# Keys turned to channels by transposing DMAs instead of matmuls with the identity

**Profiler page.** How to read it: one execution, slowest core, us unless ns; L and a number is a source line. 1 busy time by engine, 2 the same in 40 slices (tenths; PEclk the granted TensorE clock), 3 DMA queues, 4 the chain that set the end, 5 groups by cost and what they waited for, 6 DMA issues and landing times.

```text
span 1957.5 us, 22821 instructions; the slowest of 8 cores (1950.5 to 1957.5 us)
## 1 busy us (share of the span) xinstructions
PE 1836.3 (94%) x9332; PEld 881.2 (45%) x9332; DVE 420.2 (21%) x812; ACT 329.6 (17%) x667; POOL 121.4 (6%) x147
## 2 busy tenths in 40 slices
PE   2559999889999999999999999999999999999998
PEld 2324544554444444443554444444444444444443
DVE  2313110332452121214562000000000010001024
ACT  4002111653210011111442000000000000001010
POOL 1000000100000000000010000000000000000000
PEclk9669999899999999999999999999999999999999
DMA  9999699866987777776769478766776655646857
GB/s 240 171 170 190 113 174 163 135 105 101 151 137 123 126 127 128 116 134 130 172 158 123 54 75 86 72 73 73 85 83 62 80 65 81 87 74 104 111 110 265
DMA packets 157943, 236.23 MB, mean 121 GB/s; under 512 B 7888, under 2 KB 120592, under 8 KB 153232
## 3 DMA queue, kind: packets, MB, share of 16 engines
q0 software_dynamic: 146080, 181.15, 66.1%
q1 hardware_dynamic: 10608, 45.22, 7.4%
q10 hardware_dynamic: 1152, 8.39, 1.1%
HBM read 394.89 MB, written 21.00 MB: 212 GB/s over the span
## 4 chain that ended last, share of the span: by engine, by line
PE 85%; DMA 10%; DVE 2%; issue 1%; ACT 0%; SPq 0%; DVEq 0%; ACTq 0%; POOLq 0%
PE bank L609 63%; PE bank L920 12%; DMA big<-w_ada 5%; PE bank L610 5%; DMA big<-x1s 1%; PE bank L590 1%; PE bank L602 1%; PE bank L777 1%; DMA big<-xin 1%; DMA ys<-big 1%; PE bank L662 1%; DMA big<-w_down 1%; DMA big<-w_o 1%; DMA x1s<-big 1%; PE bank L875 1%
## 5 line engine op out<-in xcount | busy, mean ns | idle before, releaser
L609 PE MATMUL bank<-big 128*128 128x512 bf16 x5818 | 1318.0, 378 | 9.3 <-DVE big L1387 4.5
L609 PEld LDWEIGHTS bank<-big 128*128 128x128 bf16 x5818 | 569.1, 98 | 684.7 <-issue 25.8
L920 PE MATMUL bank<-big 128*128 128x512 bf16 x1408 | 304.2, 379 | 2.8 <-DMA big<-w_down 1.6
L920 PEld LDWEIGHTS bank<-big 128*128 128x128 bf16 x1408 | 137.6, 98 | 169.4 <-issue 3.7
L1426 DVE TENSOR_TENSOR big<-bank,big 128x512 bf16<-128x512 f32 x88 | 60.8, 692 | 544.1 <-PE bank L610 538.3
L610 PE MATMUL bank<-big 128*128 128x512 bf16 x422 | 159.1, 377 | 0.0
L1102 ACT ACTIVATE big<-bank 128x512 f32<-128x512 f32 x88 | 52.5, 597 | 545.5 <-PE bank L610 545.5
L1057 ACT ACTIVATE big<-bank 128x512 bf16<-128x512 f32 x64 | 38.2, 597 | 292.2 <-PE bank L610 292.2
L1126 DVE COPY big<-bank 128x512 f32<-128x512 f32 x24 | 16.6, 691 | 269.8 <-PE bank L590 269.6
L1438 DVE TENSOR_TENSOR big<-bank,big 128x512 f32<-128x512 f32 x32 | 22.1, 690 | 239.5 <-ACT big L1109 231.1
L590 PE MATMUL bank<-big 128*32 128x512 bf16 x384 | 31.1, 453 | 35.1 <-DMA big<-w_ada 35.1
(11 more groups left out here) (138 smaller groups left out, 797.8 us busy)
## 6 DMA issues: line engine op xcount, KB each, us to landing
big<-w_ada POOLq DMA_DIRECT2D x24, 2048.0 KB, 18.3
big<-w_in POOLq DMA_DIRECT2D x18, 2048.0 KB, 27.3
big<-w_gate POOLq DMA_DIRECT2D x22, 1024.0 KB, 15.8
big<-w_up POOLq DMA_DIRECT2D x22, 1024.0 KB, 20.8
big<-w_down POOLq DMA_DIRECT2D x14, 1408.0 KB, 14.0
big<-xin SPq DMA_DIRECT2D x18, 1024.0 KB, 11.8
x1s<-big ACTq DMA_DIRECT2D x8, 1024.0 KB, 5.0
big<-x1s SPq DMA_DIRECT2D x8, 1024.0 KB, 12.2
```

The source lines that it names most:

```text
L609: T.matmul(ps, lhsT=lhs(k), rhs=rhs(k), start=(k == 0), stop=False)
L920: mm = T.matmul(ps[:, :], lhsT=actT[t // 4][:, k0 + k, (t % 4) * 128:(t % 4 + 1) * 128], rhs=w[:, k, :], start=(kk == 0 and k == 0), stop= ...
```

**Old kernel.**

| what | value |
|---|---|
| median of 3 runs | 1963.34 us (1958.58 to 2171.06) |
| profiled execution's own time | 1958.56 us |
| its span, slowest core (core 5) | 1957.5 us (other cores 1950.5 to 1954.7) |
| PE busy | 1836.3 us (94%) |
| DVE, ACT, POOL busy | 420.2, 329.6, 121.4 us |
| chain that ended last | PE 85%, DMA 10%, DVE 2%, issue 1% |
| DMA queue q0 (slabs), q1 (SyncE, ScalarE) | 66.1%, 7.4% of 16 engines |
| 163.6 to 220.8 us (end of the slab of columns 0 to the first copies of the prompt's keys) | PE 57.13 us, clock 1.00, DMA share 0.92 |
| 233.1 to 259.2 us (after the first half of the prompt's keys) | PE 26.10 us, clock 1.00, DMA share 1.01 |
| 271.4 to 285.0 us (after the second half) | PE 13.60 us, clock 1.00, DMA share 0.92 |
| 285.0 to 309.0 us | PE 24.00 us, clock 1.00, DMA share 1.03 |
| w_ada's slab issued at 271.97 us | landed after 15.7 us |

**Task.**

```python
q, k, v, u, vb, ga, gb = split(h @ w_in)          # h: RMSNorm of x, modulated; 2048 wide
# prompt (context) tokens: 256 per request, dense attention, 8 heads of 128
s = einsum('bqhd,bkhd->bhqk', q, k) * ATTN_SCALE ; p = softmax(s) ; o = p @ v
# latent tokens: an 8 x 16 window of their own grid, with a bias per head, and
# all 512 cached context keys in the same softmax
s_w = einsum('bqhd,bjkhd->bhqjk', q_r, k_w) * ATTN_SCALE + bias
s_c = einsum('bqhd,bchd->bhqc', q_r, k_ctx) * ATTN_SCALE
p = softmax(concatenate([s_w, s_c]))
# outputs: y_prompt, y_sample, and the prompt's k and v as state_k, state_v
```

**Patch.** All matmuls with the identity on keys go, and with them their evacuations by ScalarE and VectorE. SyncE issues 32 DMAs with `transpose=True`, 128 x 128 bf16 each, for the cached keys, and 16 for each half of the prompt's keys, in its one queue between its other DMAs. The waits that hung on the matmuls hang on the DMAs: GpSimd's on the places of the bias tables of heads 1 and 2, ScalarE's before it writes kb16, and TensorE's before the attention.

```diff
@@ sp_program
+            sp.wait_ge("kc_a", "in")
+            sp.wait_ge("kc_b", "in")
+            sp.wait_ge("pe", "slab", ("win", 0))
+            for h in range(NH):
+                for t in range(4):
+                    src = KCa[:, t, h * 128:(h + 1) * 128] if t < 2 else KCb[:, t - 2, h * 128:(h + 1) * 128]
+                    S.dma_start(out=kcT[:, h, t * 128:(t + 1) * 128], in_=src, transpose=True).then_inc(*tick("kc", "in", h, t, n=16))
+            mark("kc", "in")
             n = 0
             for c0 in range(1024, 3072, 512):
...
+                if c0 < 2048:
+                    cs = (c0 - 1024) // 512
+                    sp.wait_ge("act", "kb16", cs, 3)
+                    for j in range(4):
+                        for t in range(4):
+                            S.dma_start(out=kTP[:, cs * 4 + j, t * 128:(t + 1) * 128], in_=kb16[:, t, j * 128:(j + 1) * 128],
+                                        transpose=True).then_inc(*tick("kp", "part", cs, j, t, n=16))
+                    mark("kp", "in", cs)
@@ pool_program
                 if key == ("bias", 1):
 
-                    pool.wait_ge("pe", "kc", 7)
+                    pool.wait_ge("kp", "in", 1)
                 if key == ("bias", 2):
 
-                    pool.wait_ge("pe", "k", 7, 0)
+                    pool.wait_ge("kp", "in", 1)
@@ pe_program
-                    for j in range(4):
-                        h = cs * 4 + j
-                        e = either()
-                        EV[("k", h, 0)] = e
-                        pe.wait_ge("act", "kb16", cs, 3)
-                        ps = bank(next_bank(b6), e, "k", h, 0)
-                        for t in range(4):
-                            mm = T.matmul(ps[:, t * 128:(t + 1) * 128], lhsT=kb16[:, t, j * 128:(j + 1) * 128], rhs=identb,
-                                          start=True, stop=True)
-                        mm.then_inc(*tick("pe", "k", h, 0))
...
-                if si == 1:
-                    pe.wait_ge("kc_a", "in")
-                    pe.wait_ge("kc_b", "in")
-                    for h in range(NH):
-                        ps = bank(next_bank(b6), "act" if h % 2 == 0 else "dve", "kc", h)
-                        for t in range(4):
-                            src = KCa[:, t, h * 128:(h + 1) * 128] if t < 2 else KCb[:, t - 2, h * 128:(h + 1) * 128]
-                            mm = T.matmul(ps[:, t * 128:(t + 1) * 128], lhsT=src, rhs=identb, start=True, stop=True)
-                        mm.then_inc(*tick("pe", "kc", h))
...
+            pe.wait_ge("kc", "in")
+            pe.wait_ge("kp", "in", 1)
@@ act_program
                     for t in range(4):
                         if cs == 0:
-                            act.wait_ge("pe", "kc", 7)
+                            act.wait_ge("kc", "in")
                         else:
-                            act.wait_ge("pe", "k", 3, 0)
+                            act.wait_ge("kp", "in", 0)
                         act.wait_ge("pe", "kp", cs, t)
                         A.copy(out=kb16[:, t, :], in_=banks[BK[("kp", cs, t)]][:, :]).then_inc(*tick("act", "kb16", cs, t))
```

More of the change, by code:

```diff
@@ L1014, in act_program @@
                             *tick("act", "v", cs, t))
[L1015 to L1018, removed]
             for n, w in enumerate(WIDTH):
@@ L1239, in dve_program @@
                         n_ += 1
[L1240 to L1244, removed]
                 else:
@@ L1253, in dve_program @@
                     ada(*ms)
[L1254 to L1257, removed]
             def normalise(u):
```

**Forecast.** TensorE was taken to bound the kernel where the change acts. Saving 6.1 us of matmuls against a 7 us wait gave +1, with small losses +2: 1965 us, with 8 chances in 10 for 1953 to 2005.

**Effect.** Run time went up by 0.76%.

The changed kernel takes 1973.46 us (median), the kernel before 1963.34 us; the ratio is 1.0076, 95% interval 1.005 to 1.0101. The times given are medians over all runs of a kernel, some of them slow (one die at a lower clock), while the ratios compare fast runs alone; their means are 1961.1 us before and 1976.0 us after. So the change costs some 15 us, of which the two profiled executions show 13: the mean span of the eight cores goes from 1953.3 to 1966.4 us. All of these 13 us, and 3 us more, are there when the attention begins: its first matmul of a prompt's scores starts at 352.5 us before and at 368.9 us after (means of the eight cores).

What follows compares the result with a forecast made beforehand.

Steps and rivals of the forecast that it cites:

- the sum: Whole kernel: 6.1 us of matmuls saved against a 7 us TensorE wait gives +1, with small losses elsewhere +2.
- Removed matmuls, 6.1 us: TensorE's path: 64 identity matmuls go, saving 2.3 us for cached keys and 1.9 us for each prompt half.
- The first 32 DMAs, for the cached keys, are free: SyncE's queue: they can start near 163.6 us and are wanted near 220, so 1.7 us each is free.
- The first sixteen of the prompt's keys, "some 26 us" to spare: SyncE's queue: the 16 transposing DMAs after the cached keys' 32 were said to have some 26 us.
- the 1.3 us of my estimate: SyncE's issue of one transposing DMA under traffic: estimated at three times a plain issue's 0.42 us.
- The last sixteen hold back the slab of columns 2560: GpSimd's queue: DMAs land near 290 us, the slab behind head 1's bias near 310; TensorE waits 7 us.
- The slack of 1.2 us: Before the change, the slab of columns 2560 landed at 307.6 us and TensorE began on it at 308.83.
- Traffic, the rival: Follow-ups' rival: transposing DMAs take the slabs' bandwidth, so the slab is late anyway, time above 1968 us; no chance given.
- The strongest way to the other side, 4 us each and 2040 us: Transposing DMAs take 4 us or more among slabs' packets, cached keys end 70 us late; slower by over 2%: 0.21.

**Why the prediction was right in its range, and where its steps failed.**

The prediction said 1965 us, within 1953 to 2005, and called a time within 2% the likeliest. The kernel took 1973.46 us, 0.8% above the kernel before. The range held, and so did the time within 2%. The mechanism did only in part: by the ratio the change costs 15 us (10 by the medians), where the sum was +2. That the range held in spite of it is owed to its width of 52 us more than to the sum. The sum had no term for one whole wait and none for the slow clock behind either wait.

**The main cause.** The transposing DMAs of the prompt's keys come in two series of sixteen, each of which keeps SyncE's queue for 21 to 41 us, depending on the kernel and on what else moves. Matmuls had done the same in 1.9 us. What needs their end, or stands behind them in a queue, makes TensorE wait twice, 7.6 and 8.3 us on core 0. With only the cached keys turned by DMA the kernel took 1956.65 us (ratio 0.9972); with only the prompt's, 1980.9 us (1.01); the kernel before took 1963.34. Moving one slab ahead of the bias table that waited for the second series brought the changed kernel from 1973.46 to 1962.49 us with all 64 DMAs in place. So most of the loss is waiting, not work, and with the other waits' causes moved too it is all gone (1960.81 us).

**Removed matmuls, 6.1 us: held as far as it can be seen.** TensorE has 64 matmuls fewer. The 2.3 us for the cached keys show in the kernel that turns those alone: its attention starts 2.7 us earlier. The 3.8 us for the prompt's keys were never seen by themselves.

**The first 32 DMAs, for the cached keys, are free: held, with nothing to spare.** They kept SyncE for 49.5 us, from 167.7 to 217.2 us, 1.55 us each, where 1.7 us each was said to be free. ScalarE waited for them until 219.1 us, 1.6 us after its input was ready, and TensorE not at all.

**The first sixteen of the prompt's keys, "some 26 us" to spare: this step failed.** It was said that this time was there, and it was not set against the series' length; sixteen times the 1.3 us of my estimate would have been 21 us and have fitted. They took 32.3 us (2.0 us each), while w_ada, a bias table and the slab of columns 2048 went through the DMA engines beside them, at a share of 1.06. ScalarE had its first input at 254.0 us and waited until 264.7 us for the place of the bf16 copy. TensorE did not feel that yet. But the four tiles now reached VectorE in one bunch, and the fourth needed the staging place of the first, whose output to state_k took 8.8 us to land, as it had before (8.7), when the tiles came 3.45 us apart. So VectorE stood until 275.1 us, and TensorE for 7.6 us on core 0, up to 15.2 us on others, with 2.3 us of slow clock behind it. No term of the sum stood for that. With a second place for the bf16 copy and a fourth staging place, both in one run, this wait was gone; the kernel took 1969.58 us, since the wait for the slab grew instead.

**The last sixteen hold back the slab of columns 2560: the mechanism held, and the size came out by two errors that nearly cancel.** Estimated at 1.3 us each, 1.34 us measured. Their start was put at 267 us and was 276.3, pushed back by the wait that had been missed; so they landed at 298.8 instead of 290, and the slab near 320 instead of 310. TensorE was itself late by the first wait, and so it waited 8.3 us on core 0 (6.2 to 10.0 on the eight) where 7 were predicted. The clock behind this wait, 2.6 us more, was not in the sum either. The slack of 1.2 us that the sum took off was that of core 5; six of the other cores had already waited 0.4 to 1.9 us for this slab before the change.

The account for core 0 up to the attention (351.2 to 364.9 us, +13.7): waits 7.6 + 8.3, slow clock 2.3 + 2.6, less 6.1 us of matmuls, less 0.6 us that it had waited for this slab before, less 1.2 us by which this run was ahead already before any of this (142.7 for 143.9 us). That makes +12.9.

**Why repairing it did not bring the 6 us back.** Three edits, one upon the other, took away the wait for the slab (by its order), the wait for the places (by a second place for the bf16 copy and a fourth for staging), and the outputs of v from behind the series (by issuing them from ScalarE). The first brought the time to 1962.49 us, the first two together to 1962.45, all three to 1960.81 (ratio 0.9991, interval 0.9979 to 1.0003): never clear of the kernel before. With the first edit the old wait for VectorE's staging place was still there, and with the next two TensorE found another thing that hung on the last series each time. The series itself grew: 21.4 us in the changed kernel, then 23.0, 34.8 and 40.7 us for the same sixteen DMAs. The DMA share beside it was 0.42, 0.90, 1.00 and 1.00.

**Traffic, the rival, was not the direct cause, but has a part in the size.** The slab of columns 2560 was not late by bandwidth: in the changed kernel the DMA engines were at a share of 0.24 from 281.0 to 297.7 us, while GpSimd waited. In the other direction it counts: the same sixteen DMAs took longest where slabs went beside them all the time. The share alone does not tell the pace, as the 32 for the cached keys went at 1.55 us each beside a share of 1.23. The Trainium skill says of them in "Advanced Engine Details and Errata", section X-Bar Transpose (TRN2), that "TRN2 transpose DMAs are as fast as regular DMAs". This trace differs for blocks of 128 x 128: with the DMA engines at a share of 0.12, each kept SyncE for 1.23 us, 27 GB/s for its 32 KB, while a plain output of 256 KB kept it for 0.33 us.

**The strongest way to the other side, 4 us each and 2040 us: did not come.** The slowest series took 2.5 us for each DMA, and single ones up to 7.6 us.

**What to carry to other kernels.**

A DMA that does TensorE's work for nothing is not free if it is one of a series in an ordered queue: multiply its pace under the real traffic by the count, and set the end of every series against the first thing that waits for it and against all that stands behind it in that queue and in the queues of its waiters. Do that for each series, not only for the one with the least slack. And where a late end lets several tiles go at once, count the places behind them: three staging places were enough for tiles 3.45 us apart, and not for four in one bunch. In this kernel the swap pays where some 50 us lie free for 32 DMAs (the cached keys: ratio 0.9972) and not where sixteen have 24 us until their place is wanted again (the prompt's: 1.01). The Trainium skill's "DMA: Bandwidth & Descriptors", section Rules for kernel authors, advises to join many small transfers and calls those under 64 KB mostly overhead. The 1.23 us for 32 KB fit that; no run here tried larger blocks.

**What the runs showed of the hardware.**

- A transposing DMA of 128 x 128 bf16 within SBUF kept SyncE for 1.24 us at the median on the prompt's line (1.1 to 4.4 us), three to four times the 0.33 to 0.43 us of a plain one. The series went at 1.34 us each with the slabs mostly away, and at 2.0, 2.2 and 2.5 us each at DMA shares of 1.06, 1.00 and 1.00; but the 32 for the cached keys went at 1.55 us each at a share of 1.23:

```profile
L428 SPq DMA_TRANSPOSE big<-big x32: 1105/1237/4352, 229.9 to 296.4; - x32
L420 SPq DMA_DIRECT2D sk<-big x8: 332/338/344, 220.5 to 275.8; - x8
```

- The slowing sits in a few of them: the median beside slabs is near that without (1.34 us in the first series, 1.33 in the slowest), while single ones hold SyncE for up to 4.4 and 7.6 us. With the slabs gone, the last ten of the second series of the changed kernel were all alike, 1.23 us each at a DMA share of 0.12, and landed 2.3 us after their issue, where those of the first series took 3.6 to 25.3 us. So the 1.23 us do not come from load on the DMA engines; they stay when these are nearly idle:

```profile
L428 SPq DMA_TRANSPOSE big<-big x10: 1232/1234/1237, 285.0 to 296.4; - x10
...
DMA to landing us min/median/max: 2.3/2.3/2.3
```

- The 64 of them added 10,240 packets to the queue of SyncE and ScalarE (10,608 before, 20,848 after) for 2.1 MB: 160 packets each, of some 205 bytes.
- A wait of 8 us on TensorE cost some 30% more than itself: 2.3 us behind 7.6 and 2.6 behind 8.3. TensorE stood still, then had 1.2 GHz (0.50) for some 4 us, then 2.4 GHz (1.00) again. Behind longer waits this cost did not grow with them: 3.0 us behind 14.2 (with the slab moved ahead) and 1.6 behind 15.4 (with the two new places).
